# The order of two heads' output matmuls in a state-space mixer

**Profiler page.** One profiled execution on the slowest core, in us unless ns is written; L12 is line 12 of the kernel. 1 busy time (PEld: TensorE's weight loads), 2 busy tenths in 40 slices (PEclk: granted clock), 3 DMA queues, 4 the chain that ended last, 5 costly groups with the idle time before them and its releaser, 6 DMA issues.

```text
span 2064.0 us, 24990 instructions
## 1 busy us (share of the span) xinstructions
PE 1988.6 (96%) x8724; PEld 1590.2 (77%) x8724; DVE 973.7 (47%) x1024; ACT 890.0 (43%) x1112; POOL 803.7 (39%) x361
## 2 busy tenths in 40 slices
PE   5999999998999999999999999999999999999998
PEld 4777777776788888887888888777676678888886
DVE  8777777766634433223222222346776432222223
ACT  2555555555355555113443422355555333343321
POOL 3222222223344444444444445442222344444453
PEclk9999999999999999999999999999999999999999
DMA  6233333332232323222222233222221222322231
GB/s 269 102 122 110 113 122 122 118 116 72 72 102 91 101 92 102 92 100 73 91 102 94 99 102 103 83 84 67 71 65 48 81 76 97 102 91 101 93 111 71
DMA packets 54323, 202.58 MB, mean 98 GB/s; under 512 B 6032, under 2 KB 6160, under 8 KB 53392
## 3 DMA queue, kind: packets, MB, share of 16 engines
q1 hardware_dynamic: 54288, 202.10, 28.6%
HBM read 199.98 MB, written 2.10 MB: 98 GB/s over the span
## 4 chain that ended last, share of the span: by engine, by line
PE 87%; DVE 7%; ACT 3%; issue 2%; DMA 0%; POOL 0%; DVEq 0%; SPq 0%; ACTq 0%
PE bank L519 26%; PE bank L520 25%; PE bank L524 25%; DVE ADA L1253 2%; DVE TG L1249 1%; PE bank L866 1%; PE bank L774 1%; PE bank L868 1%; PE bank L867 1%; PE bank L619 1%; PE bank L797 1%; PE bank L763 1%; PE bank L541 1%; DVE MIX L1173 1%; DVE ARENA L1335 1%
## 5 line engine op out<-in xcount | busy, mean ns | idle before, releaser
L428 POOL TENSOR_TENSOR WL<-ring,WH 128x1024 fp32r<-128x1024 f32 x309 | 759.8, 2459 | 1177.4 <-ACT WH L891 1177.2
L519 PE MATMUL bank<-HH,WL 128*128 128x512 f32 x1864 | 752.3, 404 | 10.4 <-ACT HH L905 4.8
L520 PE MATMUL bank<-HH,WH 128*128 128x512 f32 x1864 | 738.9, 396 | 0.0
L891 ACT ACTIVATE WH<-ring 128x1024 fp32r<-128x1024 f32 x317 | 335.6, 1060 | 832.6 <-PE bank L524 778.3
L524 PE MATMUL bank<-HL,WH 128*128 128x512 f32 x1864 | 463.6, 390 | 1.3 <-DVE HL L1173 1.3
L519 PEld LDWEIGHTS bank<-HH,WL 128*128 128x128 f32 x1864 | 358.8, 192 | 96.8 <-issue 20.3
L520 PEld LDWEIGHTS bank<-HH,WH 128*128 128x128 f32 x1864 | 358.3, 192 | 77.2 <-issue 3.8
L524 PEld LDWEIGHTS bank<-HL,WH 128*128 128x128 f32 x1864 | 349.8, 188 | 77.7 <-DVE HL L1173 4.5
L520 PE MATMUL bank<-FH,WH 128*128 128x512 f32 x544 | 211.7, 389 | 0.0
L519 PE MATMUL bank<-FH,WL 128*128 128x512 f32 x544 | 211.7, 389 | 0.0
L1381 DVE TENSOR_TENSOR TG<-TG,bank 128x512 f32<-128x512 f32 x44 | 30.3, 688 | 301.7 <-PE bank L524 301.7
(11 more groups left out here) (246 smaller groups left out, 1840.7 us busy)
## 6 DMA issues: line engine op xcount, KB each, us to landing
ring<-in_stream SPq DMA_DIRECT2D x365, 512.0 KB, 3.3
ARENA<-in_ada SPq DMA_DIRECT2D x6, 1024.0 KB, 16.0
XT<-in_xt SPq DMA_DIRECT2D x1, 2048.0 KB, 17.3
result<-XT SPq DMA_DIRECT2D x4, 512.0 KB, 2.7
vec<-in_vec SPq DMA_DIRECT2D x1, 220.0 KB, 2.6
```

The costliest lines, as they stand in the source:

```text
L428: nc.gpsimd.tensor_tensor(WL[:, slot, :], ring[:, u % RING, :], WH[:, slot, :].bitcast(F32), ALU.subtract).then_inc(w_low, 1)
L519: mm(out_ap, part(WL, base, loc, k), xh(k), start=(start and k == 0), stop=False)
L520: mm(out_ap, part(WH, base, loc, k), xh(k), start=False, stop=False)
L891: A(WH[:, split_at(base, loc)[1], :], ring[:, u % RING, :], ACT.Copy).then_inc(w_high, 1)
```

**Old kernel.**

- Time, median of 3 runs: 2065.72 us (2064.86 to 2078.61)
- Profiled execution: 2065.72 us
- its span in the trace: 2064.0 us
- TensorE matmuls busy: 1988.6 us (96%)
- VectorE busy: 973.7 us (47%)
- ScalarE busy: 890.0 us (43%)
- GpSimd busy: 803.7 us (39%)
- TensorE in the chain of waits: 87%

**Computes.**

```python
seg = a_cs[:, :, :, None] - a_cs[:, :, None, :]
decay = jnp.exp(jnp.where(causal, seg, -jnp.inf))
cb = jnp.einsum('bclgn,bcsgn->bclsg', cc, bc)
y_diag = jnp.einsum('bclsg,bclsgm,bcsgmp->bclgmp', cb, decay, xdt)
...
y = (y_diag + y_off).reshape(bsz, seqlen, n_heads, hd)
return y + xf * d_skip.astype(jnp.float32)[:, None]
```

**Change tried.** The function that issued both heads' matmuls segment by segment, head 0 and head 1 in turn, becomes a function for one head. It is called once for head 0 and then once for head 1. Each call waits for its own head's `mm_done`.

```diff
-                def heads_y(a, b):
-
-                    pe.wait_ge(r["mm_done"], 4 * t + 2 * a + 2)
+                def head_y(a, hh, b):
+                    pe.wait_ge(r["mm_done"], 4 * t + 2 * a + hh + 1)
                     for i in range(NT):
-                        for hh in range(2):
-                            last = mm(bank[b][hh * 64:(hh + 1) * 64, i * P:S], N["XD"][a][:, i * P + hh * 64:i * P + (hh + 1) * 64],
-                                      N[f"ED{hh}"][:, SEG_OFF[i]:SEG_OFF[i] + SEG_W[i]], start=(i == 0), stop=(i == NT - 1))
-                            if i == NT - 1:
-                                last.then_inc(r["y_mm"], 1)
+                        last = mm(bank[b][hh * 64:(hh + 1) * 64, i * P:S], N["XD"][a][:, i * P + hh * 64:i * P + (hh + 1) * 64],
+                                  N[f"ED{hh}"][:, SEG_OFF[i]:SEG_OFF[i] + SEG_W[i]], start=(i == 0), stop=(i == NT - 1))
+                    last.then_inc(r["y_mm"], 1)
...
                 pe.wait_ge(r["xd_done"], 2 * t + 2)
-                heads_y(0, 2)
+                head_y(0, 0, 2)
+                head_y(0, 1, 2)
...
                 pe.wait_ge(r["y_skip"], 2 * t + 3)
-                heads_y(1, 2)
+                head_y(1, 0, 2)
+                head_y(1, 1, 2)
```

**Outcome.** The kernel now needs 0.6% more time.

The changed kernel took 2080.2 us (median of 15 runs, 2075.91 to 2090.61) against 2068.02 us for the kernel before (median of 15 runs on the same chips). The ratio is 1.006, with a 95% interval of 1.004 to 1.008: slower by 12.2 us as the medians stand, between about 8 and 17 us as the interval stands.

The account below looks back on a forecast made before the run. The prediction took TensorE to bound the stage of the four head pairs. Seven calls losing 2.2 us each add 15.4 us to 2065.7 us, giving 2081 us, with a range of 2074 to 2086 us.

Parts of the forecast that it names:

- The split wait gains nothing: Output matmuls in the head pairs: TensorE's own projection leads straight into them, so starting head 0 on the first product gains nothing.
- The alternating heads run side by side: Output matmuls before the change: two alternating heads run in the time of one, 2.30 us.
- A call loses 2.1 to 2.3 us: Output matmuls, head after head: a call costs about 4.6 us, less 0.1 to 0.2 us overlap, adding 2.1 to 2.3 us.
- The eighth call is free: Last output-matmul call: it would end near 1599.4 us, and VectorE reads its bank only at 1600.18, so slack covers it.
- Seven calls at 2.2 us make 15.4 us, 2081 us in all: Sum over the counting calls: 7 x 2.2 = 15.4 us added to 2065.7 us gives 2081 us.
- The other side: Output matmuls: TensorE could still overlap both heads over most of their length, using different column halves; time stays about 2066 us.
- Upward, delayed evacuations add waits: After the output matmuls: delayed evacuations could make the eighth call count and add small waits, reaching about 2085 us.

**Why the prediction was right, and where its sum was off.**

The main cause: each head's output matmuls take 64 of TensorE's columns (128*64 in the profile's rows, where the projections have 128*128) and write their own half of the bank's partitions; that is called a column half here. While the matmuls of two heads alternated, they ran side by side. Issued one head after the other, they share only a part of the time. The group of both heads' matmuls, a call in what follows, went from 2.30 to 3.86 us. There are eight calls, and the seven on the path to the end make 7 x 1.56 = 10.9 us. With the new order alone and the old wait put back, the kernel took 1.0056 times as long as before (1.0036 to 1.0075), and its stretch from the first to the eighth call grew by 11.02 us in an execution without a drop of the clock there. With the old order and the new waits the ratio to the kernel before was 0.9995 (0.9968 to 1.0023).

- *The split wait gains nothing.* Right. In both kernels the chain of waits reached the first call of a loop pair straight from TensorE's own projection, and the old order with split waits took the old time.
- *The alternating heads run side by side.* Right, and it was read from one comparison: eight matmuls of two heads took 2.30 us, and four of the same shapes, one head of the attention values, also took 2.30 us. The Trainium skill says the same in TensorEngine Tiling (Array Packing), Key Properties: different tiles of the array can load weights and multiply in parallel. The trace agrees, with starts 0.01 us apart.
- *A call loses 2.1 to 2.3 us, because the heads meet only at the last matmul of head 0, for 0.1 to 0.2 us.* This term was mis-sized. The loss is 1.56 us, as the overlap is 0.74 us; the 0.1 to 0.2 us were an estimate for which no row was given. The error was to let head 1 start only when head 0's last matmul is under way. It starts with the fifth of head 0's eight recorded matmuls, while three of head 0 have yet to start. With the short segments moved to the middle of each head, it again started with the fifth, the overlap grew to 1.17 us and the call fell to 3.43 us.
- *The eighth call is free.* Right. VectorE read that bank behind its own work, 5.42 us after the start of the call in both kernels, when even the call of 3.86 us was over, so seven calls count.
- *Seven calls at 2.2 us make 15.4 us, 2081 us in all.* The measured 2080.2 us lie close by, partly by luck. The forecast set 15.4 us on a median of 2065.7 us; the measured runs of the kernel before had a median of 2068.02 us, and the difference was 12.2 us. The step that was too large by 4.5 us was nearly made up by these 2.3 us and by the spread of the runs. Of the spread, the profiled execution of the changed kernel shows one source: a call that ran in part at the lower clock (1.2 GHz, granted 0.50) took 5.35 us in place of 3.86. With the old order and the split waits such a call took 3.92 us in place of 2.30, so a drop does not need the new order; whether the new order makes drops more frequent is not shown.
- *The other side: TensorE overlaps the heads over most of their length.* It came true in part, for 0.74 of 2.30 us. With the heads alternating in blocks of two segments the overlap was nearly whole: 2.35 us a call, and a ratio to the kernel before of 0.9994 (0.9975 to 1.0013).
- *Upward, delayed evacuations add waits.* On the path to the end they did not: with the new order and the old wait, the stretch from the first to the eighth call grew by 11.02 us, and seven times 1.56 us leaves 0.1 us of it. VectorE did wait longer for these matmuls, 7.1 us in total in the changed kernel against 0.9 us, but nearly all of that lay off the path.

**What to carry to other kernels.**

Two matmul sequences that write different column halves of TensorE are best issued in turn, but not necessarily one by one: here, against strict turns, blocks of four recorded matmuls cost 0.05 us a call, and blocks of eight, a whole head, cost 1.56 us. To see whether such pairing is at work, compare the start-to-start time of the group with that of a group of the same shapes for one half alone. A semaphore that is split finer was worth nothing here, where the chain of waits enters the group from the same engine.

**What the runs showed that was not expected.**

TensorE did not start these matmuls strictly in the order of the program. In the changed kernel the first matmul of head 1 started at 1.56 us into the call, and three records of head 0, which the kernel issues ahead of it, started at 1.77, 1.99 and 2.10 us. Within one column half the order was kept, as far as the columns of the records tell the heads and segments apart: in the changed kernel, and with the short segments moved to the middle. The Trainium skill states in TensorE: Matmul & The Clock Gate, The mechanism, that matmuls start and end in program order. The starts here differ from that for matmuls in different column halves, and the measurement decides. How far ahead TensorE looks is shown here only for this shape: three recorded matmuls of one half waiting behind a running one, whether they are long or short. The two orders of the segments rule out a fixed time and a fixed number of columns. Whether TensorE counts matmuls or instructions with their weight loads was not tried.
